# Second model: lora features from the unnormalised residual, pool features from normalised tiles, and another order of squares and weights

### What is the reference?

```python
h = rms_norm_2(x, norm1_g[l]) * (1 + sc1) + sh1
p = h @ w_in[0]                     # layer 1: w_in and v_down side by side
ps = token_shift(p[..., :N_SHIFT], mu_shift[l])
z_pool = p[..., N_SHIFT:N_SHIFT + D_POOL]
...
x = x + gt1 * (mixed @ w_out[l])
h2 = rms_norm_2(x, norm2_g[l]) * (1 + sc2) + sh2
gate, up = jnp.split(h2 @ w_gu[l], 2, axis=-1)
x = x + gt2 * ((jax.nn.silu(gate) * up) @ w_down[l])
```

### What was edited?

`norm_twice` goes, and `norm` is no longer called in front of layer 1 of the second model. Both places use `scaled`, which gains a `twice` mode for layer 0. The lora weights are multiplied with `x` times gain without the root, in the banks 5, 7 and 3 (`lora_pe`), as soon as the additions have freed those banks. The matmuls for the squares, for the three columns of shift times weight and for the spread stand between them; the matmuls without a reader are gone. DVE makes the column sums of the lora weights ahead of the first addition (`before_lora`, `shift_column`). Afterwards DVE multiplies each lora tile with the root (`rooted`), ACT adds the column's number (`add_column`). The pool features are multiplied from normalised tiles (`pe_next_normalised`), which DVE and ACT make after the root is spread (`normalised`, `normalise_hi`, `lower`). In `scaled`, which gate-up uses as well, ACT rounds the second weight slot after all eight squares and not after the seventh tile's rounding, and DVE does the third pair of squares inside the loop of additions.

```diff
@@ scaled
+            for t in range(ST):
+                at = 16 + 2 * (ST * i + t)
+                ins = nc.tensor.matmul(ps[:, 4, at:at + 2], k.sq(i)[:, t * P:t * P + P],
+                                       twice.sum_cols[:, self.order[i], :], start=True, stop=True)
...
                 nc.scalar.activation(k.hi[:, m, :], k.x[:, m, :], ACT.Copy, scale=gain(m)).then_inc(n.hi, 1)
-                if i == KD - 2:
-                    k.schedule.hi(act, last_u, 1)
-                k.square_act(act, n, i, m)
-            k.root_act(act, n)
+                k.square_act(act, n, i, m, pairs=not twice)
+            k.schedule.hi(act, last_u, 1)
...
-                if i in (3, 5):
+                if not twice and i in (3, 5, 7):
                     k.six_dve(dve, n, i // 2 - 1)
             lo_of(KD - 1)
-            k.six_dve(dve, n, 2)
-            k.six_dve(dve, n, 3)
+            if not twice:
+                k.six_dve(dve, n, 3)
...
+            between = {(0, 1): lambda pe: part_sums(pe, 4), (0, 2): lambda pe: part_sums(pe, 5),
+                       (0, 3): lambda pe: part_sums(pe, 6), (0, 5): last_part_sums, (0, 7): spread_both}
@@ inputs
+        def lora_pe(pe):
+
+            for s, banks in ((0, lora_bank[0:2]), (1, lora_bank[2:3])):
...
+                for at, k in enumerate(order):
+                    if s == 0:
+                        pe.wait_ge(n.hi, at + 1)
...
+                    if (s, at) in between:
+                        between[s, at](pe)
...
-            self.pe_feature(pe, u["pool"])
+            lora_pe(pe)
+            self.pe_next_normalised(pe, u["pool"], n, order)
             self.pe_feature(pe, u["rkv"])
...
         def act_part(act):
...
+            for at in range(5):
+                normalise_hi(act, at)
+            self.schedule.hi(act, u_l + 1, 1)
+            for at in range(5, KD):
+                normalise_hi(act, at)
             for b in range(3):
...
+                add_column(act, b)
             act.wait_ge(shift_ok, 5)
...
+            dve.wait_ge(n.root, 2)
+            normalised(dve, 0)
+            normalised(dve, 1)
+            self.schedule.lo(dve, u_l + 1, 0)
+            for at in range(KD):
+                lower(dve, at)
+                if at + 2 < KD:
+                    normalised(dve, at + 2)
+            self.schedule.lo(dve, u_l + 1, 1)
+            rooted(dve, 0)
+            rooted(dve, 1)
+            shift_dve(dve, 1, 0, self.col("mu_l0"), A[:, self.LORA, :])
+            dve.drain()
+            rooted(dve, 2)
+            dve.drain().then_inc(ring.bank_free[3], 1)
+            shift_dve(dve, 2, 1, self.col("mu_l1"), A[:, self.LORA + 1, :])
+            shift_dve(dve, 3, 0, self.col("mu_l2"), A[:, self.LORA + 2, :])
             if final_x is not None:
                 final_x(dve)
```

More of the change, by code:

```diff
@@ L125 @@
 PlainParts = namedtuple("PlainParts", "n gain order sums spread root_wide root_ok")
-ScaledParts = namedtuple("ScaledParts", "n gain shift order between root_wide root_ok column_at columns_ok")
+ScaledParts = namedtuple("ScaledParts", "n gain shift order between root_wide column_at")
 Conditions = namedtuple("Conditions", "load add sums")
@@ L1109, in spread, with last_part_sums, spread_both @@
             k.spread_pe(pe, n, k.token_cols(0), 6)
+        def last_part_sums(pe):
+            columns(pe)
+            part_sums(pe, KD - 1)
+        def spread_both(pe):
+            k.spread_pe(pe, n, r12, 6)
+            k.spread_pe(pe, n, r1, 4, wait=False)
         def act_part(act):
@@ L2814, in gate_tile, with inputs @@
         return self.arena[:, self.YB + q - 8 if q < 12 else self.K + q - 12, :]
-    def inputs(self, n, pool_w, lora_w, x_final, final_x=None):
+    def inputs(self, late, pool_w, lora_w, x_final, final_x=None):
+        n, gain, shift, order, between, root_wide, column_at = late
         nc, core, ring, ps, A = self.nc, self.core, self.ring, self.ps, self.arena
@@ new lines, in normalise_hi, with normalised @@
+        def normalise_hi(act, at):
+            act.wait_ge(n.normed, at + 1)
+            if at < KD - 1:
+                act.wait_ge(input_spent, at + 1)
+            else:
+                act.wait_ge(ring.done[1], u_l + 1)
+            nc.scalar.activation(self.hi[:, order[at], :], normed[at], ACT.Identity, bias=shift(order[at])).then_inc(n.hi, 1)
+        def normalised(dve, at):
+            m = order[at]
+            nc.vector.scalar_tensor_tensor(normed[at], self.x[:, m, :], gain(m), root_wide, ALU.mult, ALU.mult)\
+                .then_inc(n.normed, 1)
@@ new lines, in lower, with rooted @@
+        def lower(dve, at):
+            dve.wait_ge(n.hi, KD + at + 1)
+            nc.vector.scalar_tensor_tensor(self.lo[:, order[at], :], normed[at], shift(order[at]),
+                                           self.hi[:, order[at], :].bitcast(FP32), ALU.add, ALU.subtract).then_inc(n.lo, 1)
+        def rooted(dve, b):
+            m = lora_rows[b]
+            dve.wait_ge(ring.done[b // 2], u_l + 1)
+            nc.vector.tensor_tensor(pad[b % 2][0:m, W:W + S], ps[0:m, lora_bank[b], :], root_wide[0:m, :], ALU.mult)\
+                .then_inc(n.normed, 1)
@@ L3715, in gate_up, with after_down @@
+    def after_down(self, down, twice=None):
+        total = self.arena[:, 13, :]
+        return down.scaled(self.gain1, self.shift1, self.arena[:, 12, :], self.small[:, 4:7],
+                           [total[:, 0:P], total[:, P:2 * P], total[:, 2 * P:2 * P + 64]],
+                           self.before_lora(down), twice)
     def gate_up(self, late, params, down):
@@ L3720, in gate_up @@
         u = self.u0["gu"]
-        n, gain, shift, order, between, root_wide, root_ok, column_at, columns_ok = late
+        n, gain, shift, order, between, root_wide, column_at = late
         silu_ok, used, spent = core.sem("silu_ok"), core.sem("silu_used"), core.sem("act_spent")
```

237 lines of the change are left out of this document (118 added, 119 removed).

### What does the profiler show before the change?

How to read it: one execution, slowest core, us unless ns; L and a number is a source line. 1 busy time by engine, 2 the same in 40 slices (tenths; PEclk the granted TensorE clock), 3 DMA queues, 4 the chain that set the end, 5 groups by cost and what they waited for, 6 DMA issues and landing times.

```text
span 3523.2 us, 52850 instructions
## 1 busy us (share of the span) xinstructions
PE 3481.0 (99%) x21438; PEld 2847.9 (81%) x21438; DVE 2198.1 (62%) x3114; ACT 1344.2 (38%) x1576; POOL 0.2 (0%) x4
## 2 busy tenths in 40 slices
PE   8999999999999999999999999999999999999998
PEld 6788778888877887888888778888888778888887
DVE  6878667876288786687763666664233567673233
ACT  6565433322274654333222444233222443332223
POOL 0000000000000000000000000000000000000000
PEclk9999999999999999999999999999999999999999
DMA  4222224553233222345532331133222330132222
GB/s 132 82 74 70 82 94 158 175 195 134 89 96 90 70 72 72 120 144 191 190 120 87 96 130 38 50 124 104 95 96 87 95 132 27 62 132 95 95 96 72
DMA packets 275391, 366.57 MB, mean 104 GB/s; under 512 B 22668, under 2 KB 221056, under 8 KB 273920
## 3 DMA queue, kind: packets, MB, share of 16 engines
q1 hardware_dynamic: 249936, 313.44, 27.7%
q10 hardware_dynamic: 25264, 50.43, 4.2%
HBM read 353.89 MB, written 9.96 MB: 103 GB/s over the span
## 4 chain that ended last, share of the span: by engine, by line
PE 92%; DVE 4%; DVEq 1%; ACT 1%; issue 1%; DMA 0%; ACTq 0%; SPq 0%
PE banks L249 26%; PE banks L250 26%; PE banks L251 26%; PE banks L3317 1%; PE banks L3333 1%; PE banks L3261 1%; PE banks L2218 1%; PE banks L3210 1%; PE banks L2244 1%; PE banks L2261 1%; PE banks L1511 1%; PE banks L1524 1%; PE banks L588 0%; DVE w_lo L171 0%; PE banks L589 0%
## 5 line engine op out<-in xcount | busy, mean ns | idle before, releaser
L249 PE MATMUL banks<-act_hi,w_hi 128*128 128x512 f32 x4064 | 1606.5, 395 | 7.0 <-DVE act_lo L534 2.5
L251 PE MATMUL banks<-act_hi,w_lo 128*128 128x512 f32 x4064 | 1583.9, 390 | 0.0
L250 PE MATMUL banks<-act_lo,w_hi 128*128 128x512 f32 x4064 | 1582.6, 389 | 0.0
L171 DVE TENSOR_TENSOR w_lo<-w_raw,w_hi 128x2048 fp32r<-128x2048 f32 (+1 forms) x280 | 629.3, 2248 | 582.7 <-ACT w_hi L165 577.6
L249 PEld LDWEIGHTS banks<-act_hi,w_hi 128*128 128x128 f32 x4064 | 763.0, 188 | 199.8 <-issue 34.6
L251 PEld LDWEIGHTS banks<-act_hi,w_lo 128*128 128x128 f32 x4064 | 762.1, 188 | 162.4
L250 PEld LDWEIGHTS banks<-act_lo,w_hi 128*128 128x128 f32 x4064 | 762.8, 188 | 157.6 <-issue 3.8
L165 ACT ACTIVATE w_hi<-w_raw 128x2048 fp32r<-128x2048 f32 (+1 forms) x280 | 527.0, 1883 | 909.4 <-PE banks L251 861.0
L2428 DVE SCALAR_TENSOR_TENSOR arena<-arena,small 128x512 f32<-128x512 f32 x168 | 126.3, 752 | 13.2 <-issue 0.5
L249 PE MATMUL banks<-w_hi,act_hi 128*128 128x256 f32 x384 | 110.2, 287 | 0.4 <-DVE w_lo L171 0.4
L250 PE MATMUL banks<-w_lo,act_hi 128*128 128x256 f32 x384 | 108.6, 283 | 0.0
(11 more groups left out here) (427 smaller groups left out, 3388.6 us busy)
## 6 DMA issues: line engine op xcount, KB each, us to landing
w_raw<-in_w_in SPq DMA_DIRECT2D x98, 1024.0 KB, 5.4
arena<-in_ada_w ACTq DMA_DIRECT2D x24, 2048.0 KB, 8.0
w_raw<-in_ffn_up SPq DMA_DIRECT2D x48, 1024.0 KB, 5.2
w_raw<-in_w_gu SPq DMA_DIRECT2D x44, 1024.0 KB, 5.1
w_raw<-in_ffn_down SPq DMA_DIRECT2D x24, 1024.0 KB, 4.9
w_raw<-in_w_down SPq DMA_DIRECT2D x20, 1024.0 KB, 4.9
w_raw<-in_w_out SPq DMA_DIRECT2D x16, 1024.0 KB, 5.0
w_raw<-in_w_branch SPq DMA_DIRECT2D x12, 1024.0 KB, 5.1
```

Source lines behind the costliest of these rows:

```text
L171: self.core.nc.vector.tensor_tensor(view(self.lo[:, s]), view(self.raw[:, s]), view(self.hi[:, s]).bitcast(FP32), ALU.subtract)\
L249: nc.tensor.matmul(out, wh, ah, start=first, stop=False)
L250: nc.tensor.matmul(out, wh, al, start=False, stop=False)
L251: return nc.tensor.matmul(out, wl, ah, start=False, stop=last)
```

### How fast was the old version?

| | us |
|---|---|
| median of three runs | 3529.09 |
| lowest, highest | 3527.29, 3531.93 |
| the profiled execution, whole time | 3525.38 |
| its span | 3523.2 |
| PE busy | 3481.0 |
| DVE busy | 2198.1 |
| ACT busy | 1344.2 |

### Faster or slower?

The edit hardly moved the run time (+0.15%).

The changed kernel takes **3532.05 us** (median of 20 runs, 3530.89 to 3536.25) against 3527.90 us of the kernel before (median of 20 runs; one of them took 7043.58 us, is left out of the ratio, and has no trace that tells why). The ratio is 1.0015, with a 95% interval of 1.0008 to 1.0021: 0.15% slower. That is within the 0.2% that the prediction called no measurable difference, but the interval leaves out 1, so the loss is small and real. By the ratio the change costs 5.3 us (2.8 to 7.4), by the two medians 4.2; the forecast was 4.9, and 3532.05 is 2 us under its 3534.0.

The account below looks back on a forecast made before the run. The prediction took PE's queue (99% busy) as the bound. Lora seams 3.4 + 1.6 and 3.7 + 1.6, gate-up -5.4, sum to +4.9 us on the median 3529.09: 3534.0 us, range 3522 to 3541.

Parts of the forecast that it names:

- The bound: Whole kernel: PE, busy 99% of the span, sets the time; only its queue and the holes in it count.
- PE's part of seam A: Layer 0, down projection to lora features: spread starts at 1962.85, PE ready for pool features at 1970.1, through at 1992.0.
- DVE's chain at seam A: Layer 0: new DVE work delays the split rkv weights to 1999.9; PE waits 7.9 us, rkv starts +3.4 us.
- Seam B: Layer 1, down projection to lora features: spread at 2744.1, PE waits 8.6 us, rkv starts +3.7 us.
- The table loads: ACT's table loads before tanh and sigmoids: 1.28 us each by the trace, with no drain behind them.
- the longer price: About 2.66 us per table switch, from the Trainium skill: layer 1's tail 2.8 us longer, sum +7.7.
- The clock behind the holes: Half clock behind the two 8 us PE holes: 1.6 us each, bounds 0 and twice that.
- the second rival: Slower clock: a fall at gate-up (+3.3) and twice the slow stretch behind the holes (+3.2); 3540.5 us, chance 0.27.
- Gate-up: The two gate-up seams: new ACT and DVE order closes the pair-sum hole at full clock, -2.7 us each, -5.4 both.
- The third rival: Gate-up: pair sums end no sooner and PE stands as before; +5.4 on the sum, 3539.4 us, chance 0.05.
- The sum: All terms: layer 0 3.4 + 1.6, layer 1 3.7 + 1.6, gate-up -5.4, together +4.9 us, giving 3534.0 us.
- The first rival: The cover holds: rkv weights are not late, PE keeps what it wins; -15.0 in all, 3514 us, chance 0.08.

Follow-up runs that it names:

- the first experiment: The changed kernel with the weights of the first rkv pair rounded and split earlier, ahead of pool work: 3513.49 us, ratio 0.9963.
- the last experiment: The first experiment with layer 1's narrow lora column sums moved from before the additions to behind the root: 3510.01 us, ratio 0.9943.

### Why was the prediction right, step by step?

**The bound.** That PE's queue sets the time, and that its holes and its clock are what moves it, held in every run. The early split on the kernel before moved nothing; on the changed one it moved 18.6 us.

**PE's part of seam A.** Predicted were the spread at 1962.85, the pool features through at 1992.0; measured 1962.48 and 2000.62 - 8.72 = 1991.90. The cost of 48 matmuls and the sums was right to half a us.

**DVE's chain at seam A.** Predicted: final gain from 1987.1, weights ready at 1999.9; measured 1987.59 and 2000.57. The spread came 0.4 us early and the chain from it to the final gain took 0.9 us more than the sum said. 0.56 us of that is the wait at 1975.48: ACT rounds the second pool slot (1.9 us) between two normalised tiles, and the sixth tile is late. I had counted ACT's rounding of the first slot and taken the second as hidden. So the term was +3.4 and measured +4.3, of which 0.2 is the earlier end of the down projection.

**Seam B.** The offset of 3.89 us that layer 1 already carries in (read at the last down matmul; gate-up's spread came 3.92 us late) has to be taken off. Then the additions start at 2721.2 (predicted 2721.1), the sums at 2738.9 (2738.8), PE waits 1.94 us (1.8). The narrow columns took 0.25 + 2.45 = 2.7 us, my middle value was 2.4. "The spread starts at 2744.1" came out 1.7 us short: measured, less the offset, 2745.8. I had 5.3 us from sums to spread (0.96, then 12 matmuls at 4.35 from gate-up); here it was 6.90, with the sums slow too (1.87 us) and the 12 matmuls at 5.17. That is not a fixed price: with the same wait of 1.9 us, the first experiment took 5.35 and the run with the later activations 5.36, as predicted, and the run without the final gain 6.88. Why it differs is not shown.

Behind the spread two errors nearly cancel, and that is luck. DVE ended its shifts 2.7 us later than predicted (1.7 from the spread, 1.0 behind it, mostly in the tiles, where ACT's rounding again came in between), but ACT's tail took 3.94 us and not 5.2: I had put both table loads behind the last shift, and the first of them ran at 2772.42, while DVE was still shifting. So the weights came 1.5 us late, and the term was +3.7 and measured +5.2. The hole was 7.3 us and not 8.6, because PE itself came 2.8 us later: 1.7 from the spread, and most of the rest in the pool features, where it stands about 0.2 us each for the late tile (2763.50) and for the second split (2767.92).

**The table loads.** Each took 1.28 us, and behind the one at 2775.56 the sigmoid starts at 2776.85. So the price from the rows held, and the sum with the longer price (+7.7) isn't borne out.

**The clock behind the holes.** "I take this price, 1.6, once for each" was too low: 2.4 and 2.0 us. The bound of twice the price held. Of the second rival, this half came true in part: 4.4 us in place of 3.2, of a possible 6.4.

**Gate-up.** Predicted -2.7 for each seam, measured -2.5 and -2.8 in the traces. The other half of the second rival (a fall in 1.9 us of small matmuls) didn't come; the stretch shows 1.00. The third rival fell with the two runs on the gate-up order.

**The sum.** The lora seams and their clock loss were 10.3 us in the forecast and 13.9 in the traces; gate-up 5.4 and 5.3. So the mechanism was right at each place, and four of its sizes were too small: +0.9 at seam A, +1.5 at seam B, +0.8 and +0.4 for the clock. The forecast was still met in the total. Of the 3.6 us too little, the medians show nothing: with the old gate-up order the lora seams cost 10.4 us. The profiled execution of before lay 2.5 us under its median and the piece ahead of the second gate-up gave 1.1, which together is about as much, but the 10.4 has an interval of 6.7 to 14.8, which holds 13.9 too. Whether the traces overstate the loss or the medians understate it is not shown. That the sum came within 2 us is partly luck.

**The first rival,** that the cover holds, gave 3514 us. It didn't happen; with the split moved up the time comes to 3513.49, near it, though by moving the split and with the 1.9 us wait for the pair sums still there.

### What carries over to other kernels?

When work is taken off the bounding engine and given to a helper, lay the helper's queue out to the next thing that the bounding engine will want from it, and move that thing ahead of work that nobody waits for; here four moved calls were worth about four times what the change had lost. A result near zero can hide a gain and a loss that are each worth having or undoing apart, so split a change that has several places before judging it. And when one chain is shortened and the wait shrinks by only a part, there is a second chain of nearly the same length: find it in the trace before cutting the first further.

### What did the runs show of the hardware?

The granted clock was at 1.2 GHz where groups of small matmuls met a wait of only 1.08 us (gate-up of before, 0.51) or 1.94 us (seam B, 0.52). It was at 2.4 GHz where the same groups stood without a wait (gate-up of after, 1.00), and with a wait of 0.56 us behind a spread (the last experiment). The two runs on the gate-up order took the wait away and put it back, and the fall came and went with it. Elsewhere it is less regular: in the stage of 64x64 matmuls a wait of 1.06 us is followed by half clock in the early split on the kernel before (2958 to 2961 us, 0.52) and not in the kernel before (1.00). The slow stretch can begin in the small matmuls themselves: eight records took 1.87 us and not 1.03. With the same wait of 1.9 us they took 1.12 us in the first experiment, so how much falls into it differs from run to run.

A hole of 7 to 9 us costs 2.4 and 2.0 us beyond itself in the changed kernel, since the matmuls behind it run at half clock at first. The same two stretches in the other traces with such holes give 1.9 us (the hole of 7.32 without the final gain) to 2.8 us (8.70 with the activations later, 7.71 without the column sums). A shorter hole isn't cheaper: the one of layer 1, cut to 4.18 us by the later activations, costs 3.0 us, and the six us behind it show 0.50:

```profile
2783.80:2789.80 6.00, 5.96 (x14) 4.75 (x15) 3.02 (x6) 2.29 (x5) 0.00 (x0) 0.50 0.55 175
```

A summing instruction on 64 columns costs DVE 0.35 us (2.45 us for seven, below), on 256 columns 0.55 (3.86 for seven). A quarter of the columns takes 64% of the time, so four narrow pieces cost DVE more than one wide one.

```profile
2718.64 3.86 DVE L3752 SCALAR_TENSOR_TENSOR arena<-w_raw,small,arena 128x256 f32<-128x256 f32 x7
...
2722.74 2.45 DVE L3752 SCALAR_TENSOR_TENSOR arena<-w_raw,small,arena 128x64 f32<-128x64 f32 x7
```
